# The shared expert moved into the expert loop, and a final normalisation split between VectorE and two other engines

## The edit

The mixer no longer computes the shared expert; its row tile stores ALPHA times x1 to `y_acc`, and x1 itself is not stored. The tables are made in the same stage as the experts, without a barrier between. The shared expert is run as the first 16 blocks there, with rows in their own order and scale 1, its weights as turn 0 of the two weight buffers. VectorE scales both halves of a block's output by the token's weight and by (1 + g2); before, ScalarE did one half, and (1 + g2) came in the final stage. That stage then loads `y_acc` alone, all 16 tiles into buffers of their own. On twelve tiles VectorE does the whole normalisation; on tiles 1, 5, 9 and 12 ScalarE normalises and GpSimd scales and shifts.

```diff
 # mixer, one row tile
-                for k in range(DC):
-                    mm = pe.matmul(bank[5][:, :], u2t[:, k, :], ws13[:, k, :], start=(k == 0), stop=(k == DC - 1))
-                mark(mm, ("sh", tt))
-                need(pe, DV, ("hs", tt))
...
-                for n in range(2):
-                    for k in range(2):
-                        mm = pe.matmul(bank[2 + n][:, :], hst[:, k * P:(k + 1) * P], ws2[:, k, n * 512:(n + 1) * 512],
-                                       start=(k == 0), stop=(k == 1))
...
+                need(act, DV, ("x1", tt))
...
+                do(act.activation(ysh, x1[tt % 2], ACT.Copy, scale=ALPHA), ("ysh", tt), wait=False)
 # expert stage, SyncE
+            sp.dma_start(raw13[:, 0, :], t["ws13"].rearrange("(p c) n -> p (c n)", c=DC)).then_inc(w13_loaded[0], 16)
+            sp.dma_start(raw2[:, 0, :], t["ws2"].rearrange("(p c) n -> p (c n)", c=2)).then_inc(w2_loaded[0], 16)
+            need(sp, DV, "turn_e")
 # expert stage, TensorE
+            def step(b, q, j, turned):
+                up(b, q, j)
+                pe.wait_ge(x_gathered[q], turned)
+                pe.wait_ge(xt_low, b * 2 + 4)
+                turn_x(q)
+                down(b - 1, 1 - q, j - 1)
...
+                turn_h(b, q)
...
+            for b in range(1, NSH + 1):
+                step(b, b % 2, b - NSH, 16 * ((b + 2) // 2 + 1))
+            n = pe.value_load(used[0:1, 0:1], min_val=1, max_val=NBLK)
             with pe.Fori(0, NPAIR) as i:
                 with pe.If(n > i * 2):
                     for s in range(2):
...
+                        step(i * 2 + s + 1 + NSH, 1 - s, i * 2 + s + 1, i * 16 + 32 + 16 * s + 8 * NSH)
 # expert stage, VectorE
-                        dve.tensor_scalar(yo[s][:, 0:512], bank[5][:, :], list_w[:, bass.ds(b - 1, 1)], None,
-                                          ALU.mult).then_inc(yo_d, 1)
+                for half, freed in ((0, yo_left), (1, yo_right)):
+                    c = slice(512 * half, 512 * half + 512)
+                    scale = 1.0 if isinstance(b, int) else list_w[:, bass.ds(j - 1, 1)]
+                    dve.scalar_tensor_tensor(out=yo[1 - q][:, c], in0=bank[5 + half][:, :], scalar=scale,
+                                             in1=g2p1[:, c], op0=ALU.mult, op1=ALU.mult).then_inc(freed, 1)
 # expert stage, GpSimd: rows of a shared block
+            def load_rows(b):
+                pool.dma_start(xg[b % 2][:, :], U2[b * P:(b + 1) * P, :]).then_inc(x_gathered[b % 2], 16)
 # final stage, VectorE
+            def stats(b):
+                x, st = xa[:, b, :], fs[:, b, 0:12]
+                dve.wait_ge(rows_in[b], 16)
+                step(dve.bn_stats(st[:, 0:6], x[:, 0:512]))
+                dve.wait_ge(own, step(dve.bn_stats(st[:, 6:12], x[:, 512:1024])))
+                dve.bn_aggr(fs[:, b, 12:14], st).then_inc(tile_stats, 1)
...
+                dve.wait_ge(own, step(dve.scalar_tensor_tensor(out=x, in0=x, scalar=fs[:, b, 12:13], in1=ln2g[:, :],
+                                                               op0=ALU.subtract, op1=ALU.mult)))
+                dve.wait_ge(tile_std, b + 1)
+                dve.wait_ge(own, step(dve.reciprocal(fs[:, b, 15:16], fs[:, b, 14:15])))
+                dve.scalar_tensor_tensor(out=x, in0=x, scalar=fs[:, b, 15:16], in1=ln2b[:, :],
+                                         op0=ALU.mult, op1=ALU.add).then_inc(tile_done, 1)
```

More of the change, by code:

```diff
@@ L1258, in build @@
     list_w = sb(moe, "list_w", [P, NTAB])
[L1259 to L1267, removed]
+    nb = sb(moe, "nb", [NE, 8])
+    nbi = sb(moe, "nbi", [NE, 2], I32)
+    iob = sb(moe, "iob", [NE, NTAB])
@@ L1269, in build @@
+    ioe = sb(moe, "ioe", [NE, 1])
+    cmp = sb(moe, "cmp", [NE, NTAB])
+    hot = sb(moe, "hot", [NE, NE])
+    r = [sb(moe, f"row{i}", [1, NTAB]) for i in range(6)]
+    urow = sb(moe, "urow", [1, 2])
     GROUPS = [(0, P), (P, NTAB - P)]
-    lidx = sb(small_t, "lidx", [P, 2], I32)
-    by_block = sb(small_t, "by_block", [P, 2, P, 2], I32)
-    tok_f = sb(small_t, "tok_f", [P, 2, P])
+    lidx = sb(moe, "lidx", [P, 2], I32)
+    by_block = sb(moe, "by_block", [P, 2, P, 2], I32)
+    tok_f = sb(moe, "tok_f", [P, 2, P])
@@ L1273, in build @@
     lists_read = top.enter_context(nc.semaphore("lists_read"))
[L1274 to L1334, removed]
-            do(dve.tensor_copy(urow[:, 1:2], bank[5][0:1, 8:9]))
-            do(dve.tensor_copy(used[:, 0:2], urow[:, :]))
-            need(dve, PE, "o")
-            do(dve.tensor_tensor(r[0][:, :], iob[0:1, :], bank[4][0:1, 0:NTAB], ALU.subtract))
-            do(dve.tensor_scalar(r[1][:, :], bank[3][0:1, 0:NTAB], float(CAP // P), None, ALU.mult))
-            do(dve.tensor_tensor(r[1][:, :], r[0][:, :], r[1][:, :], ALU.add))
-            do(dve.tensor_scalar(r[1][:, :], r[1][:, :], float(NE * CAP // P), None, ALU.min), "row")
-            need(dve, PE, "row")
-            for g, (o, w) in enumerate(GROUPS):
-                do(dve.tensor_copy(lidx[0:w, g:g + 1], bank[0][0:w, g:g + 1]), "lidx")
-            do(dve.tensor_scalar(urow[:, 1:2], urow[:, 1:2], -1.0, None, ALU.add))
-            do(dve.tensor_scalar(r[2][:, :], bank[6][0:1, 0:NTAB], urow[:, 1:2], None, ALU.min))
-            do(dve.tensor_scalar(r[5][:, :], r[2][:, :], urow[:, 1:2], None, ALU.is_lt))
-            do(dve.tensor_scalar(r[2][:, :], r[2][:, :], 1.0, None, ALU.add))
-            do(dve.tensor_copy(tab[:, :, NEED], r[2][:, :]))
-            do(dve.tensor_tensor(r[5][:, :], r[5][:, :], r[2][:, :], ALU.mult))
-            do(dve.tensor_scalar(r[4][:, :], r[0][:, :], 0.0, None, ALU.is_equal))
-            do(dve.tensor_tensor(tab[:, :, SPLIT_A], r[4][:, :], r[5][:, :], ALU.mult))
-            do(dve.tensor_scalar(r[0][:, :], r[0][:, :], 1.0, None, ALU.is_equal))
-            do(dve.tensor_tensor(r[4][:, 0:NTAB - 1], r[4][:, 0:NTAB - 1], r[4][:, 1:NTAB], ALU.mult))
-            do(dve.tensor_tensor(r[4][:, :], r[4][:, :], r[0][:, :], ALU.add))
-            do(dve.tensor_tensor(tab[:, :, SPLIT_B], r[4][:, :], r[5][:, :], ALU.mult))
-            need(dve, PE, "turn_e")
-            do(dve.tensor_copy(turn_e[:, :], bank[7][0:1, 0:NE]))
-            dve.wait_ge(lists_read, 32)
-            for g, (o, w) in enumerate(GROUPS):
-                do(dve.tensor_copy(tok_f[0:w, g, :], by_block[0:w, g, :, 0]), "tok_f")
-            need(dve, PE, "lists")
-            do(dve.tensor_copy(list_tok[:, 0:NTAB], bank[1][:, 0:NTAB]), wait=False)
-            do(dve.tensor_copy(list_w[:, :], bank[2][:, 0:NTAB]))
@@ L1438, in load2 @@
                 sp.dma_start(raw2[:, q, :], w2v[bass.ds(e, 1)].rearrange("e p n -> p (e n)")).then_inc(w2_loaded[q], 16)
-            for q in range(2):
-                load2(load13(q, q), q)
-            with sp.Fori(1, NE // 2) as i:
-                with sp.If(turns > i * 2):
+            load2(load13(0, 1), 1)
+            with sp.Fori(1, NE // 2 + 1) as i:
+                with sp.If(turns > i * 2 - 1):
                     for q in range(2):
                         sp.wait_ge(w13_low, i * 2 + q - 1)
-                        e = load13(i * 2 + q, q)
+                        e = load13(i * 2 + q - 1, q)
                         sp.wait_ge(w2_low, i * 2 + q - 1)
                         load2(e, q)
-            pairs = sp.snap((turns + 1) // 2)
+            pairs = sp.snap((turns + 2) // 2)
             for q in range(2):
@@ L1462, in _, with mark @@
             pe.sem_inc(h_ready, 1)
-            n = pe.value_load(used[0:1, 0:1], min_val=1, max_val=NBLK)
+            def mark(mm, key):
+                mm.then_inc(PE.sem, PE.mark(key))
+            mark(pe.matmul(bank[0][0:NE, 0:1], cum_sel[:, :], ones[:, 0:1], start=True, stop=True), "count")
+            need(pe, DV, "has")
+            mark(pe.matmul(bank[1][0:NE, 0:1], maskf[0:NE, P:P + NE], nb[:, 0:1], start=True, stop=True), "end")
+            mark(pe.matmul(bank[2][0:NE, 0:1], maskf[0:NE, 0:NE], nb[:, 2:3], start=True, stop=True), "turn")
+            mark(pe.matmul(bank[5][0:1, 0:1], nb[:, 0:1], ones[0:NE, 0:1], start=True, stop=True), "blocks")
+            mark(pe.matmul(bank[5][0:1, 8:9], nb[:, 2:3], ones[0:NE, 0:1], start=True, stop=True), "turns")
+            need(pe, DV, "hot")
+            mark(pe.matmul(bank[7][0:1, 0:NE], ioe[:, :], hot[:, :], start=True, stop=True), "turn_e")
+            mark(pe.matmul(bank[3][0:1, 0:NTAB], ones[0:NE, 0:1], cmp[:, :], start=True, stop=True), "e")
+            mark(pe.matmul(bank[4][0:1, 0:NTAB], nb[:, 0:1], cmp[:, :], start=True, stop=True), "s")
+            mark(pe.matmul(bank[6][0:1, 0:NTAB], nb[:, 2:3], cmp[:, :], start=True, stop=True), "o")
+            need(pe, DV, "row")
+            for g, (o, w) in enumerate(GROUPS):
+                mm = pe.matmul(bank[0][0:w, g:g + 1], r[1][:, o:o + w], ones[0:1, 0:1], start=True, stop=True)
+            mark(mm, "row")
+            need(pe, DV, "turn_e")
             def turn_x(q):
@@ L1477, in turn_h, with up @@
                 mm.then_inc(h_turned, 1)
```

(231 more changed lines are left out.)

194 lines of the change are left out of this document (64 added, 130 removed).

## The computation

```python
x = _layer_norm(ALPHA * x + (1.0 + g1) * mix, ln1_g, ln1_b)
u = x * (1.0 + sc2) + sh2
# _moe_ffn: tokens are sorted by expert into blocks of 128, padded per expert
def body(acc, blk):
    tok, wt, e = blk
    xb = jnp.take(h_pad, tok, axis=0)
    gate, up = jnp.split(xb @ w13[e], 2, axis=-1)        # 1024 x 512
    y = (jax.nn.silu(gate) * up) @ w2[e]                  # 256 x 1024
    return acc.at[tok].add(y.astype(jnp.float32) * wt[:, None]), None
sg, su = jnp.split(h @ ws13, 2, axis=-1)                  # 1024 x 512
shared = (jax.nn.silu(sg) * su) @ ws2                     # 256 x 1024
ffn = acc[:n] + shared
x = _layer_norm(ALPHA * x + (1.0 + g2) * ffn, ln2_g, ln2_b)
```

## Where the time went without the edit

| what | value |
|---|---|
| median of three runs | 3605.14 us (3592.66 to 3610.49) |
| profiled execution, its own time | 3596.89 us |
| its span | 3595.1 us, mean granted clock 0.944 |
| TensorE busy | 3108.1 us (86%) |
| VectorE busy | 1966.0 us (55%) |
| ScalarE, GpSimd busy | 1178.6 us (33%), 1028.7 us (29%) |
| moved by DMA | 538.45 MB |
| expert blocks (gate activations) | 161 |
| last router operation of the mixer | 1778.93 us |
| TensorE busy from 1805 to 1815, 1815 to 1825, 1825 to 1835 us | 0.00, 4.41, 9.06 us |
| TensorE busy from 3430 to 3440, 3440 to 3450, 3450 to 3460 us | 10.00, 4.92, 0.00 us |

### One profiled run, no edit

The page is one execution under the profiler, slowest core; times in us unless marked ns, Lnnn a source line. Parts: engine busy times, 40 slices in busy tenths (PEclk is TensorE's granted clock), DMA queues, the critical chain, the costliest instruction groups (busy, mean ns, idle before and its releaser), DMA issues. The chain is left out here.

```text
span 3595.1 us, 60708 instructions
## 1 busy us (share of the span) xinstructions
PE 3108.1 (86%) x17084; PEld 2149.7 (60%) x17085; DVE 1966.0 (55%) x3151; ACT 1178.6 (33%) x1893; POOL 1028.7 (29%) x1309
## 2 busy tenths in 40 slices
PE   7798888988798888988779999998989999999930
PEld 3346543474345643464368877887777778887820
DVE  1067652866448562765545455555555555556447
ACT  0022221222122221222234454445554444445412
POOL 2001020010201011020324444343444444444447
PEclk9998999989999999999989999999999999999965
DMA  8510212003120212103178787778877777787645
GB/s 287 193 70 1 106 59 77 35 2 129 59 81 8 89 59 77 53 2 129 41 242 235 196 239 231 220 224 260 246 237 243 213 229 227 208 238 241 159 149 194
DMA packets 113214, 538.45 MB, mean 150 GB/s; under 512 B 15636, under 2 KB 15764, under 8 KB 91850
## 3 DMA queue, kind: packets, MB, share of 16 engines
q1 hardware_dynamic: 58444, 357.08, 27.2%
q0 software_dynamic: 51248, 170.76, 20.0%
q10 hardware_dynamic: 3408, 9.00, 0.7%
HBM read 417.10 MB, written 119.69 MB: 149 GB/s over the span
## 5 line engine op out<-in xcount | busy, mean ns | idle before, releaser
L482 PE MATMUL bank<-arena 128*128 128x512 f32 x1344 | 589.2, 600 | 49.3 <-DVE arena L914 49.3
L1486 PE MATMUL bank<-w_high,xt_high 128*128 x1288 | 520.5, 404 | 54.4 <-DVE w_low L1604 47.2
L1486 PE MATMUL bank<-w_high,xt_low 128*128 x1288 | 506.3, 393 | 0.0
L1486 PE MATMUL bank<-w_low,xt_high 128*128 x1288 | 503.0, 391 | 0.0
L482 PEld LDWEIGHTS bank<-arena 128*128 128x128 f32 x1344 | 257.7, 193 | 377.6 <-issue 322.9
L1604 DVE TENSOR_TENSOR w_low<-raw,w_high (+1 forms) x256 | 302.0, 1221 | 157.4 <-ACT w_high L1535 156.4
L1695 POOL DMA_INDIRECT y_acc<-yo,sidx x160 | 292.5, 1828 | 71.5 <-POOL sidx L1693 67.8
L1486 PEld LDWEIGHTS bank<-w_high,xt_high 128*128 128x128 f32 x1288 | 244.0, 189 | 108.4 <-issue 63.2
L1535 ACT ACTIVATE w_high<-raw (+1 forms) x256 | 256.8, 1051 | 127.1 <-issue 89.4
L1486 PEld LDWEIGHTS bank<-w_high,xt_low 128*128 128x128 f32 x1288 | 242.7, 188 | 53.8
L1486 PEld LDWEIGHTS bank<-w_low,xt_high 128*128 128x128 f32 x1288 | 243.7, 189 | 46.7
(11 more groups left out here) (407 smaller groups left out, 5019.5 us busy)
## 6 DMA issues: line engine op xcount, KB each, us to landing
raw<-in_w SPq DMA_DIRECT2D x64, 2048.0 KB, 8.8
raw<-in_w SPq DMA_DIRECT2D x64, 1024.0 KB, 5.3
arena<-in_w_in SPq DMA_DIRECT2D x29, 1536.0 KB, 6.0
arena<-in_w_mod SPq DMA_DIRECT2D x12, 2048.0 KB, 8.8
arena<-in_xt SPq DMA_DIRECT2D x5, 2048.0 KB, 17.2
factors<-in_ws SPq DMA_DIRECT2D x4, 2048.0 KB, 8.8
arena<-in_x SPq DMA_DIRECT2D x16, 512.0 KB, 8.7
x_rows<-tmp SPq DMA_DIRECT2D x16, 512.0 KB, 3.5
```

The source lines that it names most:

```text
L482: mm = pe.matmul(bank[n % 4][:, :], wb[g % 2][:, c, (n % GRP) * P:(n % GRP + 1) * P], ut[:, c, :], start=(c == 0), stop=(c == DC - 1))
L1486: mm = pe.matmul(bank[2 + q][:, :], xt_p[q][xp][:, k, :], w13p[wp][:, bass.ds(par * DC + k, 1), :].rearrange("p a n -> p (a n)"), start=(k ...
```

## Expected

It took a VectorE chain to bound the mixer's row tiles, TensorE the expert blocks and VectorE the final stage: 149 - 91 - 18 - 52 = -12 us, so 3593 us from 3605, between 3564 and 3618.

## On the chip

About level: a run takes 0.38% less time than it did.

The changed kernel takes 3588.35 us (3582.24 to 3596.84, 12 runs) beside 3604.16 us for the kernel before on the same chip: a ratio of 0.9962, 95% interval 0.9947 to 0.9976. The profiled execution takes 3588.81 us, its span is 3587.0 us. On another chip the ratio was 0.9970 (0.9957 to 0.9982).

A forecast was written before the change was run, and what follows sets the result against it.

The forecast's parts named there:

- The mixer's tail: Mixer row tiles without the shared expert's products: 8.5 us saved twice per token block plus 7, 96 us less 5.
- The new pace of 22.5 us per row tile: Mixer row tile, 31.0 us before: VectorE chain 11.6 to u2, 3.4 selection, about 0.6 rank product, 6.9 next output projection.
- a lower clock: Mixer: 5 us taken off the 96 us saving, because TensorE now waits longer.
- four times 7: Last tile of each of four token blocks: 7 us counted as saved, of a wait of 8.57 us.
- The start: First expert products at about 1805 instead of 1823 us, shared weights loading while tables are made: 18 us saved.
- The added blocks: Expert stage, TensorE full: sixteen shared-expert blocks of 46 matmul instructions at 9.3 us each add 149 us.
- small waits: Added blocks in the expert stage: waits that raise a block from 9.1 us to 9.3 us.
- The way to slower that was named: Expert stage: VectorE scaling both halves delays 176 blocks by 0.25 us each, 44 us more, 3637 us; slower given 0.15.
- The final stage: After the last matmul: 72 us of VectorE tiles plus first load and last store, about 98 instead of 150, 52 saved.
- the disturbance by GpSimd: Final stage: some 11 us added to VectorE's twelve tiles of 4.4 us and four of 2.1 us.
- a change within 0.5%: Whole kernel: time within 0.5% of the kernel before, chance 0.44; faster by over 0.5% had 0.41, slower 0.15.
- a difference of 12 us: Whole kernel: the forecast's net sum, -12 us, from 3605 to 3593 us.

## Afterwards

### Why the prediction was right, term by term, and where it was off

The main cause of the gain of 16 us (11 us on another chip): the new final stage gains more than the move of the shared expert loses. In the traces the final stage is 54.1 us shorter (96.1 instead of 150.2). Moving the shared expert saves 87.1 us in the mixer and 18.6 us ahead of the first product, and adds 151.6 us to the expert stage, a loss of 45.9 us: per row tile of 128 tokens 6.6 us came back, and its block costs 9.4. The kernel before with nothing but the new final stage took 0.9838 of its time, the whole change 0.9962, so the rest of the change costs some 45 us by the timings too; that rest was not run by itself.

- **The mixer's tail, 91 us forecast (96 less 5 for the clock), 87.1 measured.** That the shared expert's fp32 products on TensorE set the pace of a row tile was right: with those products alone taken out of the mixer, the weight loads and x1 stores kept, the expert counts came 85.9 us earlier and the kernel took 0.9775 of its time (0.9747 to 0.9803). The new pace of 22.5 us per row tile, forecast from a chain through VectorE, was undersized: it is 24.24 us. TensorE waits 4.51 us for VectorE's selection, and its granted clock is then 0.50; the rank product and the start of the next output projection take 1.7 us longer at 1.2 GHz. The forecast counted a lower clock with 5 us in all and did not put it on the chain of the tiles. So the eight tiles that were to gain 8.5 us each, 68 us or 63 with the 5 taken off, gained 53.9. The last tile of each token block, with the passage to the next, gained 29.6 us where four times 7 had been counted, and the first row tile comes 3.6 us sooner, which had no term; this made up for 5 of the 9 us that the tiles missed.
- **The start, 18 us forecast, 18.6 measured.** The first product comes 21.8 us after the first table operation instead of 40.4. The load of the shared weights needs no tables: ScalarE begins to split them 8.1 us after that operation, where the first expert's weights came 29.4 us after it. In the kernel before without the shared expert's products, and with the new final stage alone, this start stayed at 40.7 and 40.8 us.
- **The added blocks, 149 us forecast at 9.3 us each, 147.9 measured, fifteen of them at about 9.4 and the first step at 6.9.** TensorE is full in them, as its 46 instructions a block said; 46 of 51 in 10 us is 9.0 us and not the 9.1 of the forecast. What a block takes beyond that is not waiting, as the forecast's small waits had it: the profile has TensorE busy for all of the 140 us from 1733 to 1873. The other 160 steps took 4 us more than before, within what two traces of one kernel differ by.
- **The way to slower that was named, 0.25 us on each of 176 blocks because VectorE scales both halves, did not come.** With ScalarE scaling one half again (and the gate left out) the expert stage took 1772.6 and 1779.6 us, against 1772.4 and 1763.3 with the change. The timings even lean the other way, by 0.2% on one chip, where the intervals overlap, and by 0.4% across two chips; the reason is open.
- **The final stage, 98 us forecast, 96.1 measured.** VectorE sets its pace as forecast: 69.8 us from its first statistics (3514.26) to its last operation's end (3584.10), 72 forecast. A tile that VectorE does whole takes 4.11 us undisturbed (4.4 forecast), an offloaded one costs it 1.7 (2.1), and the disturbance by GpSimd is 9.9 us (four times 1.77 and 0.70; 11 forecast). A wait of 3.8 us for the second tile's rows had no term, and the smaller sizes paid for it. By these terms the offload of four tiles gains nothing, and by the forecast's own neither, 9.2 us saved for 11 lost, though the forecast did not say so: with no tile offloaded the stage was 96.3 us.

The forecast of 3593 us lay 5 us above the measured 3588; the chance that it gave to a change within 0.5% was the largest, and the ratio of 0.9962 is such a change. The step that missed, the row tile's pace, cost the forecast 9 us, of which 5 were made up elsewhere in the mixer. That the sum came so close is in part luck: such misses weigh against a difference of 12 us, and by the two traces that difference was 8 us, by the medians 16.

### What to carry to other kernels

When a change moves work from one stage to another, price each stage by its own bound and run the parts alone: here the new final stage alone gained 58 us, while the whole gained 16, because a row tile's work that gave back 6.6 us on one path cost TensorE a full block of 9.4 us on another. When an engine's work between two waits is removed, look at what its queue then waits for: TensorE's shorter work meant two waits of 4.5 us and one of 11.4 us for VectorE in each token block, and half the clock after them. Before giving elementwise tiles to GpSimd beside VectorE, subtract what VectorE's own two-input operations lose meanwhile: here 9.9 us, which took the whole gain away.

### What the runs showed of the hardware that was not expected

In the new final stage a fused VectorE operation with two inputs in SBUF takes 1.28 us by itself, and 3.05 us when it starts 1.4 us after a GpSimd operation of 3.37 us: it ends 1.08 us after GpSimd's does. The statistics operation, with one input, keeps 0.68 us beside a running GpSimd operation. The Trainium skill, page "SBUF — State Buffer", section "Who interferes with whom", says that a VectorE instruction with two SBUF inputs contends with a GpSimd instruction that reads SBUF, that the ports which the two share are an exclusive lock, and that issue order decides who blocks. The trace agrees for the VectorE operation that was second, with its 3.05 us. The exactness of the balance was the surprise: four tiles with one offloaded take 16.45 us (3536.06 to 3552.51), four undisturbed ones 4 x 4.11 = 16.44 us.

The gathers of the expert stage differ from one execution to the next: TensorE's waits for gathered rows sum to 34.8 and 29.9 us in two traces of the changed kernel, with single waits of up to 7.1 us, and the stage takes 1772.4 and 1763.3 us. Half of that difference, 4.5 us, is idle time of TensorE; the other half is busy time, 1689.6 and 1685.1 us for equally many instructions, at a mean granted clock of 0.992 and 0.994. A difference under some 10 us in this stage cannot be read from one trace of each kernel.
